# Leaving vacant rows out of the token gather of an expert block

## The chip, the cores and the metric

The kernel runs on one core of a Trainium2 chip. The metric is the time on the device in microseconds; lower is better. A core has five engines that run side by side: TensorE (PE) multiplies matrices, VectorE (DVE) and ScalarE (ACT) work elementwise, GpSimd (POOL) works elementwise more slowly and issues the gathers, SyncE (SP) issues plain transfers. The transfers of all of them run on the same 16 DMA engines.

## What is computed

A block of a hybrid encoder: a norm, attention and a short convolution, an output projection, and then a mixture of experts, with which the change has to do. Each of 1024 tokens picks two of 32 experts (`TOP_K = 2`), and its result is the weighted sum of theirs. The reference sorts the token slots by expert, pads each expert's share to whole blocks, and runs one block after the other:

```python
def hierarchical_moe(h, ...):
    ...
    dest = pad_start[se] + (jnp.arange(n_asg) - starts[se])
    ...
    xbuf = jnp.zeros((rows, d), h.dtype).at[dest].set(h[stok])
    ...
    def expert_block(args):
        xb, e = args
        return (jax.nn.silu(xb @ w_gate[e]) * (xb @ w_up[e])) @ w_down[e]
    ...
    y = ybuf[dest] * sw[:, None].astype(h.dtype)
    return jax.ops.segment_sum(y, stok, num_segments=n_tok)
```

Rows of `xbuf` that no token fills are computed but never read: `ybuf[dest]` takes only filled ones.

## The kernel before

The kernel works in stages with barriers between them: constants, norm and transpose, the mixers, the output projection, `route`, the experts, `combine`. The experts take from about 717 to 1307 us, half of a run.

`route` turns the router's logits into an order. The main part of the experts has 32 blocks (one per expert) of `BLK` = 96 rows; tokens beyond 96 for one expert go to overflow blocks behind them (`OVB` = 22, `NBLK` = 54). A chain of small VectorE operations, each waiting for the one before, finds block and row for each token slot. Two series of matmuls (L1151) then scatter the token's number, as lane (0 to 127) and tile (0 to 7), into a table of 96 rows by 55 blocks; VectorE joins the two into `row_tokens` = 128 x tile + lane (L1251, L1252). A row that no token fills gets 0, and so names token 0. At the end of this stage GpSimd clears the stage's semaphores one by one (L99), and all engines meet at a barrier.

`experts` is then called twice: with the tag m for the 32 main blocks and with the tag x for the overflow blocks, whose number is read from `over_expert` at run time; if it is zero the call does next to nothing. Per block:

- GpSimd copies the block's column of `row_tokens` into `ids` (L1372), waits for that copy, and gathers 96 rows of 1024 floats from `z2rows` in HBM into `xg` (L1374). There are two `xg` buffers. The gather for the block after the next one is issued as soon as TensorE has transposed the rows of the block before (semaphore `x_turned`). One gather more than there are blocks is issued (33), for the block behind the last.
- TensorE transposes the gathered rows (L1497); ScalarE (L1400) and VectorE (L1456) split them into a high and a low part.
- SP loads the weights in six pieces of 1 MB per expert (L1366) into six `raw` buffers, each as soon as the piece that was there has been split. ScalarE makes the high part `m_wh` (L1396), VectorE the low part `m_wl` = raw - high (L1452), into a ring of four.
- TensorE multiplies in three passes (high by high, low by high, high by low; L275 to L277): gate and up for this block, down for the block before. ScalarE applies silu, VectorE multiplies, the result is stored to `yrows` in HBM.

The first six weight pieces are loaded during `route`, so that the splits of the first expert can begin right at the barrier.

`combine` fetches the two result rows of each token from `yrows`, by `slot_of`, and adds them.

Of the kernel before, what the change touches and what calls it, by code (L numbers as in the profile page):

```python
# [18 lines left out]
ALU = mybir.AluOpType  # L19
# [3 lines left out]
SEQ, META, D = 1024, 16, 1024  # L23
# [11 lines left out]
BLK = 96  # L35
OVB = 2 * SEQ // BLK // 2 * 2 + 2
NBLK = NE + OVB
# [8 lines left out]
class Chain:  # L46
# [5 lines left out]
    def link(self, ins):  # L52
        ins.then_inc(self.sem, 1)
        self.n += 1
        self.eng.wait_ge(self.sem, self.base + self.n if self.off is None else self.off + (self.base + self.n))
# [10 lines left out]
def wait_apart(eng, sem, value, passed):  # L66


    eng.wait_ge(sem, value)  # L69
    eng.sem_inc(passed, 1)  # L70
# [1002 lines left out]
def route(c, nc, w_gate, w_up, w_down):  # L1073
# [3 lines left out]
    with ExitStack() as ctx:  # L1077
        f = lambda name, shape, dt=F32: c.sb(ctx, "r_" + name, shape, dt)
        iota_i = f("iota_i", [P, NE], I32)
        iota_e = f("iota_e", [P, NE])  # L1080
        lane_i, lane = f("lane_i", [P, 1], I32), f("lane", [P, 1])
# [17 lines left out]
        r2, ovs, full, isov, shift, blk, row, slot = (  # L1099
            f(n, [P, 2, NT]) for n in ("r2", "ovs", "full", "isov", "shift", "blk", "row", "slot"))  # L1100
# [3 lines left out]
        token_lane = f("token_lane", [P, 2 * NT, NBLK + 1], BF16)  # L1104
        token_tile = f("token_tile", [P, 2 * NT, NBLK + 1], BF16)
        lanes = f("lanes", [BLK, NBLK + 1])
        ovcmp = f("ovcmp", [P, OVB, NE])
        ove_f = f("ove_f", [P, OVB])
        pairs_f = f("pairs_f", [P, 1])
# [2 lines left out]
        p_lane = c.ps(ctx, "r_p_lane", [P, BANK])  # L1112
        p_tile = c.ps(ctx, "r_p_tile", [P, BANK])
        S = {n: c.sem("r_" + n) for n in ("made", "g_ready", "g_exp", "e_ready", "e_exp", "marked", "counted", "placed",
                                          "collected", "own")}
        tile4 = lambda ap: ap.rearrange("p t (g e) -> p t g e", e=EPG)
        with nc.Block() as block:
# [38 lines left out]
            def _(dve):  # L1156
                link = Chain(dve, S["own"]).link
                V = nc.vector
# [6 lines left out]
                ids = lambda n: iota_e[:, 0:n].rearrange("p (o e) -> p o e", o=1).to_broadcast([P, NT, n])  # L1165

                def first_of_max(values, top, eq, index, hot, n):
# [16 lines left out]
                                            op0=ALU.mult, op1=ALU.add))  # L1184
# [25 lines left out]
                for j in range(2):  # L1210
# [17 lines left out]
                link(V.scalar_tensor_tensor(out=row[:], in0=full[:], scalar=-float(BLK), in1=r2[:], op0=ALU.mult, op1=ALU.add))  # L1228
                link(V.tensor_tensor(in_row[:], along(row_f[:], BLK), spread(flat(row[:]), BLK), ALU.is_equal))
                link(V.tensor_tensor(in_block[:], along(block_f[:], NBLK + 1), spread(flat(blk[:]), NBLK + 1), ALU.is_equal))  # L1230
                link(V.tensor_scalar(token_lane[:], in_block[:], lane[:, 0:1], None, ALU.mult))
                tiles = iota_e[:, 0:NT].rearrange("p (o t z) -> p o t z", o=1, z=1).to_broadcast([P, 2, NT, NBLK + 1])
                V.tensor_tensor(token_tile[:].rearrange("p (j t) b -> p j t b", j=2),
# [14 lines left out]
                link(V.tensor_copy(c.over_expert[:, 1 + OVB:2 + OVB], pairs_f[0:1, :]))  # L1248

                dve.wait_ge(S["collected"], 1)  # L1250
                link(V.tensor_copy(lanes[:], p_lane[0:BLK, 0:NBLK + 1]))  # L1251
                link(V.scalar_tensor_tensor(out=c.row_tokens[:], in0=p_tile[0:BLK, 0:NBLK + 1], scalar=float(P),  # L1252
                                            in1=lanes[:], op0=ALU.mult, op1=ALU.add))

# [9 lines left out]
def experts(c, nc, tag, pairs, block0, w_gate, w_up, w_down):  # L1264
# [5 lines left out]
    with ExitStack() as ctx:  # L1270
        wh = [c.sb(ctx, f"{tag}_wh{s}", [P, UNIT], F32R) for s in range(RING)]
        wl = [c.sb(ctx, f"{tag}_wl{s}", [P, UNIT], F32R) for s in range(RING)]
        xg = [c.sb(ctx, f"{tag}_xg{s}", [BLK, D], F32) for s in range(2)]
        xh = [c.sb(ctx, f"{tag}_xh{s}", [P, KD * BLK], F32R) for s in range(2)]
        xl = [c.sb(ctx, f"{tag}_xl{s}", [P, KD * BLK], F32R) for s in range(2)]
        ids = [c.sb(ctx, f"{tag}_ids{s}", [BLK, 1], I32) for s in range(2)]
# [9 lines left out]
        py = c.ps(ctx, tag + "_py", [BLK, D])  # L1286
        S = {n: c.sem(f"{tag}_{n}") for n in ("w_hi", "w_lo", "unit_used", "x_turned", "x_hi", "x_lo",
                                              "silu_done", "h_done", "h_turned", "h_hi", "h_lo",
                                              "y_copied", "ids_ready", "passed")}
        raw_in = [c.sem(f"{tag}_raw_in{j}") for j in range(UNITS)] if dynamic else c.raw_in  # L1290
        gathered = [c.lasting_sem(f"{tag}_gathered{s}") for s in range(2)]
        stored = [c.sem(f"{tag}_stored{s}") for s in range(2)]
# [18 lines left out]
        def rounds(eng, step):  # L1311

            def prologue():
                step(0, 0, 0, FIRST)
                step(0, 1, 1, INNER)

            def inner(i):
                for u in range(2):
                    step(i, u, i * 2 + u, INNER)
            if not dynamic:  # L1320
                prologue()
                with eng.Fori(1, pairs) as i:
                    inner(i)
                step(pairs, 0, pairs * 2, CLOSING)
                return
            n = eng.value_load(c.over_expert[0:1, 1 + OVB:2 + OVB], min_val=0, max_val=OVB // 2)
            with eng.If(n > 0):
                prologue()
                with eng.If(n > 1):
                    with eng.Fori(1, n) as i:  # L1330
                        inner(i)
                with eng.Else():
                    eng.nop()
                step(n, 0, n * 2, CLOSING)
            with eng.Else():
                eng.nop()
# [12 lines left out]
        with nc.Block() as block:  # L1349
            @block.sync  # L1350
            def _(sp):
                def step(i, u, N, shift):
                    if dynamic:
                        e, behind = (None if drop else sp.value_load(c.over_expert[0:1, bass.ds(at, 1)], min_val=0, max_val=NE - 1)
                                     for at, drop in ((N + 1, shift == CLOSING), (N, shift == FIRST)))
                    else:
                        e, behind = N, N - 1
                    for kind in kinds(shift):
                        j = kind + shift
                        if not dynamic and (shift == FIRST or (isinstance(N, int) and N == 1 and j < 2)):  # L1360
                            continue
                        if not (shift == FIRST or (isinstance(N, int) and N == 1 and j < 2)):

                            sp.wait_ge(S["w_lo"], split(N, j - UNITS))
                        to, src = unit(raw[j], kind, behind if kind in DOWN else e, w_gate, w_up, w_down)
                        sp.dma_start(to, src).then_inc(raw_in[j], 16)  # L1366
                rounds(sp, step)

            @block.gpsimd
            def _(pool):  # L1370
                def gather(slot, column, n):
                    nc.gpsimd.tensor_copy(ids[slot][:], c.row_tokens[:, column]).then_inc(S["ids_ready"], 1)  # L1372
                    wait_apart(pool, S["ids_ready"], n, S["passed"])
                    nc.gpsimd.indirect_dma_start(out=xg[slot][:], out_offset=None, in_=c.z2rows[:, :],  # L1374
                                                 in_offset=bass.IndirectOffsetOnAxis(ap=ids[slot][:, 0:1], axis=0)
                                                 ).then_inc(gathered[slot], 16)

                def step(i, u, N, shift):
                    if shift == FIRST:
                        gather(0, slice(block0, block0 + 1), 1)  # L1380
                    if shift == CLOSING:
                        pool.wait_ge(gathered[0], i * 16 + 16)
                        return

                    pool.wait_ge(S["x_turned"], N + 1)
                    gather(1 - u, bass.ds(N + (block0 + 1), 1), N + 2)
                rounds(pool, step)
# [245 lines left out]
def program(nc, x, meta_tokens, attn_norm, w_in, b_forget, conv_w, mix_norm, w_out, ffn_norm, w_router_group,  # L1633
            b_router_group, w_router_expert, b_router_expert, w_gate, w_up, w_down, final_norm, out):
    with ExitStack() as ctx:
# [18 lines left out]
        with c.semaphores():  # L1654
            constants(c, nc, mix_norm)
            with ExitStack() as zctx:
                c.zh = c.sb(zctx, "zh", [P, KD, LP], F32R)
                c.zl = c.sb(zctx, "zl", [P, KD, LP], F32R)
                norm_and_transpose(c, nc, x, meta_tokens, attn_norm)
                mixers(c, nc, w_in, b_forget, conv_w)  # L1660
            output_projection(c, nc, x, w_out, ffn_norm, w_router_group, b_router_group, w_router_expert, b_router_expert)
            c.raw = [c.sb(ctx, f"raw{j}", [P, UNIT], F32) for j in range(UNITS)]
            c.raw_in = [c.lasting_sem(f"first_raw_in{j}") for j in range(UNITS)]
            route(c, nc, w_gate, w_up, w_down)
        with c.semaphores():
            experts(c, nc, "m", NE // 2, 0, w_gate, w_up, w_down)
            experts(c, nc, "x", None, NE, w_gate, w_up, w_down)
            combine(c, nc, final_norm, out)
# [23 lines left out]
```

## Time and profile before

| | us |
|---|---|
| median of 3 runs | 1387.9 |
| lowest and highest | 1386.5 to 1388.1 |
| the profiled execution | 1386.2 |
| span of its records, first to last instruction | 1384.4 |

| engine | busy, us | share of the span |
|---|---|---|
| TensorE | 1170.3 | 85% |
| VectorE | 875.0 | 63% |
| ScalarE | 738.4 | 53% |
| GpSimd | 146.9 | 11% |

The profile comes from one execution of its own. Its span runs from the first to the last instruction; the time of the execution contains a little more at both ends. A matmul's busy time is modelled from pipelined records, so an engine that looks busy all the time may still have room; the list of waits tells more. An idle time is put down to what ended it, by semaphore. For a DMA the page gives the time from its issue to the landing of its last byte.

### The profile page before, as it was taken

Reading aid. Unit: us, or ns where it says so; the run is one execution under the profiler, and the core shown is the slowest. Engines: PE = TensorE matmul, PEld = TensorE weight load, DVE = VectorE, ACT = ScalarE, POOL = GpSimd, SP = SyncE. Lnnn points to the kernel's source line nnn. Section 1 sums busy time; section 2 is a strip of 40 time slices with the busy share of each in tenths; the row PEclk is TensorE's granted clock in tenths of the full one; section 3 lists DMA queues with packets and bytes.
Section 4 is the critical chain, followed back from the end, with each engine's and each line's share of the span. In section 5 each row is a group of like instructions: output and inputs, shape, how many; then the busy total and the mean of one; then the engine's idle time right before and its main releaser. Section 6 shows DMA issues by size and latency. Waiting matters only on the chain. (4 is left out here: it accounts for less than half of the span.)

```text
span 1384.4 us, 18182 instructions
## 1 busy us (share of the span) xinstructions
PE 1170.3 (85%) x6126; PEld 914.2 (66%) x6126; DVE 875.0 (63%) x954; ACT 738.4 (53%) x850; POOL 146.9 (11%) x140
## 2 busy tenths in 40 slices
PE   3799999999999984999419999999999999999700
PEld 2498788879878873788316766666666666667500
DVE  4435634553554554423467888888888898888435
ACT  5334444353444434422116777777777777777322
POOL 0000000000000000101011111111111111110043
PEclk9999999999999996999659999999999999999955
DMA  3121110111111001744429999999999999999155
GB/s 132 39 78 47 32 31 15 46 46 30 46 31 46 1 17 45 252 145 162 163 104 337 385 393 397 391 393 392 392 394 396 390 401 401 394 390 392 72 181 212
DMA packets 78389, 284.10 MB, mean 205 GB/s; under 512 B 12249, under 2 KB 36825, under 8 KB 53777
## 3 DMA queue, kind: packets, MB, share of 16 engines
q1 hardware_dynamic: 66304, 241.04, 45.8%
q0 software_dynamic: 8464, 30.02, 7.1%
q10 hardware_dynamic: 3584, 12.58, 2.3%
q8 instruction: 19, 0.31, 0.1%
q14 instruction: 18, 0.14, 0.0%
HBM read 253.96 MB, written 29.66 MB: 205 GB/s over the span
## 5 line engine op out<-in xcount | busy, mean ns | idle before, releaser
L1452 DVE TENSOR_TENSOR m_wl<-raw,m_wh 128x2048 fp32r<-128x2048 f32 x192 | 437.2, 2289 | 87.9 <-ACT m_wh L1396 85.9
L1396 ACT ACTIVATE m_wh<-raw 128x2048 fp32r<-128x2048 f32 x192 | 367.7, 1918 | 149.4 <-PE m_py L277 50.7
L275 PE MATMUL m_py<-m_wh,m_hh 128*96 128x512 f32 x256 | 103.4, 404 | 8.1 <-DVE m_hl L1481 8.1
L275 PE MATMUL m_pg<-m_wh,m_xh 128*96 128x512 f32 x256 | 104.3, 407 | 6.0 <-DVE m_xl L1456 4.4
L289 PE MATMUL a_pj<-zl,a_wh 128*128 128x348 f32 (+1 forms) x416 | 106.3, 355 | 0.0
L289 PE MATMUL a_pj<-zh,a_wh 128*128 128x348 f32 (+1 forms) x416 | 106.2, 355 | 0.0
L289 PE MATMUL a_pj<-zh,a_wl 128*128 128x348 f32 (+1 forms) x416 | 105.0, 352 | 0.0
L275 PE MATMUL m_pu<-m_wh,m_xh 128*96 128x512 f32 x256 | 102.7, 401 | 0.0
L276 PE MATMUL m_py<-m_wl,m_hh 128*96 128x512 f32 x256 | 101.6, 397 | 0.0
L277 PE MATMUL m_pg<-m_wh,m_xl 128*96 128x512 f32 x256 | 101.6, 397 | 0.0
L276 PE MATMUL m_pg<-m_wl,m_xh 128*96 128x512 f32 x256 | 101.4, 396 | 0.0
L277 PE MATMUL m_pu<-m_wh,m_xl 128*96 128x512 f32 x256 | 101.0, 395 | 0.0
L277 PE MATMUL m_py<-m_wh,m_hl 128*96 128x512 f32 x256 | 101.0, 395 | 0.0
L276 PE MATMUL m_pu<-m_wl,m_xh 128*96 128x512 f32 x256 | 100.4, 392 | 0.0
L646 DVE TENSOR_TENSOR a_ptl<-a_pt,a_pth 128x512 fp32r<-128x512 f32 (+2 forms) x96 | 53.5, 557 | 63.8 <-ACT a_pth L515 46.0
L515 ACT ACTIVATE a_pth<-a_pt 128x512 fp32r<-128x512 f32 (+2 forms) x96 | 47.1, 491 | 80.2 <-PE a_pt L823 61.2
L1374 POOL DMA_INDIRECT m_xg<-z2rows,m_ids x33 | 83.4, 2529 | 27.6 <-POOL m_ids L1372 27.6
L289 PEld LDWEIGHTS a_pj<-zl,a_wh 128*128 128x128 f32 x416 | 70.3, 189 | 5.2 <-issue 1.4
L289 PEld LDWEIGHTS a_pj<-zh,a_wl 128*128 128x128 f32 x416 | 69.7, 188 | 4.3
L289 PEld LDWEIGHTS a_pj<-zh,a_wh 128*128 128x128 f32 x416 | 69.6, 190 | 3.5
L626 DVE CUSTOM_DVE_ANT_0 a_tp<-a_s,a_cb 128x144 f32<-128x144 f32 (+3 forms) x64 | 49.3, 771 | 32.4 <-PE a_s L723 28.2
L1372 POOL COPY m_ids<-row_tokens 96x1 int32 (+1 forms) x33 | 21.9, 663 | 448.4 <-PE m_px L1497 412.1
(265 smaller groups left out, 2137.7 us busy)
## 6 DMA issues: line engine op xcount, KB each, us to landing
raw<-in_w_gate_dram SPq DMA_DIRECT2D x64, 1024.0 KB, 7.9
raw<-in_w_up_dram SPq DMA_DIRECT2D x64, 1024.0 KB, 8.4
raw<-in_w_down_dram SPq DMA_DIRECT2D x64, 1024.0 KB, 7.4
a_raw<-in_w_in_dram SPq DMA_DIRECT2D x24, 512.0 KB, 3.9
yrows<-m_ys ACTq DMA_DIRECT2D x32, 384.0 KB, 7.9
yrows<-o_blank POOLq DMA_DIRECT2D x22, 384.0 KB, 4.5
a_cb<-negcum SPq DMA_DIRECT2D x8, 520.0 KB, 3.7
n_x<-in_x_dram SPq DMA_DIRECT2D x8, 512.0 KB, 3.2
```

What stands on the lines that cost most here:

```text
L275: nc.tensor.matmul(out, xh, wh, start=first, stop=False)
L276: nc.tensor.matmul(out, xh, wl, start=False, stop=False)
L277: return nc.tensor.matmul(out, xl, wh, start=False, stop=last)
L289: mm = nc.tensor.matmul(out, w[:, k, 0:m], z[:, k, at:at + n], start=n_pass == 0, stop=n_pass == PASSES - 1)
L515: ins = nc.scalar.activation(pth[:, tiles[0]:tiles[-1] + 1, cols], pt[:, 0:len(tiles) * P].rearrange("p (t q) -> p t q", q=P), ACT.Copy)
L626: link(nc.vector.tensor_tensor_reduce(tp[s % 2][:, 0:w], s3[:, 0:w], cb[:, 0:w], 1.0, NEG, ALU.add, ALU.max, top[:, s:s + 1]))
L646: ins = nc.vector.tensor_tensor(ptl[:, kt, cols], pt[:, 0:len(tiles) * P].rearrange("p (t q) -> p t q", q=P), pth[:, kt, cols].bitcast(F32 ...
L1372: nc.gpsimd.tensor_copy(ids[slot][:], c.row_tokens[:, column]).then_inc(S["ids_ready"], 1)
L1374: nc.gpsimd.indirect_dma_start(out=xg[slot][:], out_offset=None, in_=c.z2rows[:, :], in_offset=bass.IndirectOffsetOnAxis(ap=ids[slot][:, 0 ...
L1396: nc.scalar.activation(wh[s][:], raw[j][:], ACT.Copy).then_inc(S["w_hi"], 1)
L1452: nc.vector.tensor_tensor(wl[s][:], raw[j][:], wh[s][:].bitcast(F32), ALU.subtract).then_inc(S["w_lo"], 1)
```

## The change

```diff
@@ route
+        vacant = f("vacant", [BLK, NBLK + 1])
...
                 link(V.tensor_tensor(in_block[:], along(block_f[:], NBLK + 1), spread(flat(blk[:]), NBLK + 1), ALU.is_equal))
+                link(V.tensor_scalar(lane[:], lane[:], 1.0, None, ALU.add))
                 link(V.tensor_scalar(token_lane[:], in_block[:], lane[:, 0:1], None, ALU.mult))
...
                 dve.wait_ge(S["collected"], 1)
-                link(V.tensor_copy(lanes[:], p_lane[0:BLK, 0:NBLK + 1]))
+                link(V.tensor_scalar(vacant[:], p_lane[0:BLK, 0:NBLK + 1], 0.5, 2.0 * SEQ, ALU.is_lt, ALU.mult))
+                link(V.scalar_tensor_tensor(out=lanes[:], in0=p_lane[0:BLK, 0:NBLK + 1], scalar=-1.0,
+                                            in1=vacant[:], op0=ALU.add, op1=ALU.add))
@@ experts
-                                              "y_copied", "ids_ready", "passed")}
+                                              "y_copied", "ids_ready", "blanked", "passed")}
...
                     nc.gpsimd.indirect_dma_start(out=xg[slot][:], out_offset=None, in_=c.z2rows[:, :],
-                                                 in_offset=bass.IndirectOffsetOnAxis(ap=ids[slot][:, 0:1], axis=0)
-                                                 ).then_inc(gathered[slot], 16)
+                                                 in_offset=bass.IndirectOffsetOnAxis(ap=ids[slot][:, 0:1], axis=0),
+                                                 bounds_check=SEQ - 1, oob_is_err=False).then_inc(gathered[slot], 16)
 
                 def step(i, u, N, shift):
                     if shift == FIRST:
+                        for slot in range(2):
+                            nc.gpsimd.memset(xg[slot][:], 0.0).then_inc(S["blanked"], 1)
+                        wait_apart(pool, S["blanked"], 2, S["passed"])
                         gather(0, slice(block0, block0 + 1), 1)
```

The lanes are scattered as lane + 1, so that a row without a token shows as 0 and can be told from lane 0. Such a row gets 2 x 1024 added, which makes its index larger than the last token's. The gather is given 1023 as its bound and told not to treat a larger index as an error: it leaves that row out. The row of `xg` then keeps what it held; so that this is a number the first time, both buffers are filled with zeros ahead of the first gather.

On GpSimd this stands at the start of the first `experts` call. Before:

```order
L1369 UNCONDITIONAL_BRANCH [waits barrier_Pool_Activation_PE_DVE_SP_gather]
L1372 COPY m_ids<-row_tokens 96x1
L1374 DMA m_xg<-z2rows,m_ids 96x1024 [waits m_ids_ready]
L1372 COPY m_ids<-row_tokens 96x1 [waits m_x_turned]
L1374 DMA m_xg<-z2rows,m_ids 96x1024 [waits m_ids_ready]
```

and now, with `m_xg` the buffers of gathered rows, `m_ids` the index column, and line numbers moved by four:

```order
L1373 UNCONDITIONAL_BRANCH [waits barrier_Pool_Activation_PE_DVE_SP_gather]
L1385 MEMSET m_xg 96x1024 x2
L1376 COPY m_ids<-row_tokens 96x1 [waits m_blanked]
L1378 DMA m_xg<-z2rows,m_ids 96x1024 [waits m_ids_ready]
L1376 COPY m_ids<-row_tokens 96x1 [waits m_x_turned]
L1378 DMA m_xg<-z2rows,m_ids 96x1024 [waits m_ids_ready]
```

The two memsets and a wait for both of them have come ahead of the first index copy; what follows keeps its order.

## Rows read from the trace of the kernel before

**Rows 1.** Stretches: busy us (count) per engine, granted clock, DMA share, GB/s.

```profile
core 0: us, PE busy (x) PEld busy (x) DVE busy (x) ACT busy (x) POOL busy (x), PEclk, DMA share, GB/s
1000.00:1100.00 100.00, 99.75 (x471) 69.80 (x470) 88.66 (x51) 78.03 (x57) 20.04 (x12) 1.00 1.01 396
```

**Rows 2.** All waits of TensorE, 715 to 1310 us: total us, times, longest us.

```profile
PE m_px L1497 <- DMA m_xg<-z2rows,m_ids: 13.6, 1, 13.6
PE m_py L275 <- DVE m_hl L1481: 8.1, 1, 8.1
PE m_pg L275 <- DVE m_xl L1456: 4.4, 2, 2.5
```

**Rows 3.** Timeline of the experts' start: start us, us, what (idle before, releaser).

```profile
716.96 0.18 POOL L1372 COPY m_ids<-row_tokens 96x1 int32<-96x1 int32 x1 [36.29 <-POOLq L95]
...
718.08 0.97 POOL L1374 DMA_INDIRECT m_xg<-z2rows,m_ids  x1 [0.95 <-POOL m_ids L1372]
...
719.14 4.49 DVE L1452 TENSOR_TENSOR m_wl<-raw,m_wh 128x2048 fp32r<-128x2048 f32 x2 [9.45 <-ACT m_wh L1396]
720.11 2.14 POOL L1374 DMA_INDIRECT m_xg<-z2rows,m_ids  x1 [0.85 <-POOL m_ids L1372]
721.46 2.53 SPq L1366 DMA_DIRECT2D raw<-in_w_up_dram  x2
...
722.33 1.54 PE L1497 MATMUL m_px<-ident,m_xg 96*128 96x96 f32 x8 [13.64 <-DMA m_xg<-z2rows,m_ids]
...
725.76 0.74 PE L275 MATMUL m_pg<-m_wh,m_xh 128*96 128x512 f32 x1 [1.89 <-DVE m_xl L1456]
```

**Rows 4.** DMA issues on the page: count, KB each, median us to landing.

```profile
raw<-in_w_gate_dram SPq DMA_DIRECT2D x64, 1024.0 KB, 7.9
...
m_xg<-z2rows,m_ids POOLq DMA_INDIRECT x33, 10.4
```

**Rows 5.** Timeline of VectorE at the end of the routing.

```profile
708.46 0.15 DVE L1244 TENSOR_SCALAR r_pairs_f<-r_ovend 128x1 f32<-128x1 f32 x1
708.65 0.17 DVE L1245 TENSOR_TENSOR r_ovcmp<-r_pairs_f,r_iota_e 128x12 f32<-128x12 f32 x1
...
709.23 0.21 DVE L1251 COPY r_lanes<-r_p_lane 96x55 f32<-96x55 f32 x1
709.48 0.21 DVE L1252 SCALAR_TENSOR_TENSOR row_tokens<-r_p_tile,r_lanes 96x55 int32<-96x55 f32 x1
```

**Rows 6.** GpSimd's memsets: by form (busy us, mean ns), and timeline of the constants.

```profile
L939 POOL MEMSET o_blank<- 96x1024 f32 x1 | 0.9, 947 | 545.2 <-POOLq L389 545.2
...
1.37 0.20 POOL L124 MEMSET ones_bf<- 128x128 bf16 x1
1.51 0.21 POOL L124 MEMSET ident_bf<- 128x128 bf16 x1
1.95 0.29 POOL L127 TENSOR_SCALAR_AFFINE_SELECT ident<-ident 128x128 f32<-128x128 f32 x1 [0.23 <-POOL ident_bf L124]
```

**Rows 7.** GpSimd's index copies by form: busy us, mean ns, idle before.

```profile
L1372 POOL COPY m_ids<-row_tokens 96x1 int32 x30 | 21.3, 711 | 410.5 <-PE m_px L1497 410.5
...
L1372 POOL COPY m_ids<-row_tokens 96x1 int32<-96x1 int32 x3 | 0.6, 184 | 38.0 <-POOLq L95 36.3 <-PE m_px L1497 1.7
```

**Rows 8.** Issue to landing of the first gather, then of the second.

```profile
DMA to landing us min/median/max: 4.2/4.2/4.2
...
DMA to landing us min/median/max: 8.4/8.4/8.4
```

**Rows 9.** Timeline of one expert in the steady stage, and its gather's landing.

```profile
1005.47 0.82 PE L1497 MATMUL m_px<-ident,m_xg 96*128 96x96 f32 x8
...
1008.00 2.72 POOL L1374 DMA_INDIRECT m_xg<-z2rows,m_ids  x1 [0.82 <-POOL m_ids L1372]
...
1023.46 0.82 PE L1497 MATMUL m_px<-ident,m_xg 96*128 96x96 f32 x8
...
DMA to landing us min/median/max: 10.4/10.4/10.4
```

**Rows 10.** The semaphore clears of line 99: ns min/median/max, first and last start.

```profile
L99 POOLq EVENT_SEMAPHORE_RANGE_CLEAR  x151: 37/38/47, 710.1 to 1384.0; - x151
```

## What I predicted

> **What bounds the kernel now.** I read the stretches first. Between 1000 and 1100 us TensorE is busy 99.75 of 100 us at full granted clock, while the DMA engines too show a share of 1.01 and 396 GB/s [rows 1]. Two resources look full, so busy shares do not decide; the waits do. The list of TensorE's waits from 715 to 1310 us, the whole expert stage, has three lines: 13.6 us for the first gather, 4.4 us for the low part of x of the first two experts, 8.1 us at the closing step [rows 2]. In between, for some 30 experts, TensorE never waits for a weight or for a gathered row. One expert takes 18.0 us (the transposes of gathered rows begin at 1005.47 and again at 1023.46 [rows 9]), and that is TensorE's own time. So the stage is bound by TensorE; the DMA engines only keep pace. What counts for the end is when TensorE starts its first expert, because all that follows is a chain without slack.
>
> What starts it is the next view, the timeline from 717 to 726 us [rows 3]. GpSimd leaves the barrier and copies the first indices at 716.96, issues the first gather at 718.08, and its rows land in time for the transposes at 722.33. The first product follows at 725.76. Nothing else was needed at 722.33: the wait is the gather's [rows 2].
>
> **What the change takes away.** Each weight matrix half is loaded 64 times in 1 MB pieces, 2 for each of 32 experts [rows 4], so no overflow block ran and every one of 2048 token slots (1024 tokens, 2 experts each) sits in the 32 main blocks. The 33 gathers [rows 4] fetch 33 x 96 = 3168 rows, so 1120 of them are vacant: 1120 x 4 KB = 4.59 MB, at 396 GB/s 11.6 us of transfer. On the path that sets the end it is worth nothing after the first block: a gather of the steady stage is issued at 1008.00, lands 10.4 us later at 1018.4, and is read at 1023.46 [rows 9]. It has 5.1 us to spare already, and landing sooner frees nobody. What hides it is TensorE's 18 us for an expert. Only the first gather is on the path. The reference's routing, worked out on its inputs, gives expert 0 65 tokens, so 31 of 96 rows go: 31 x 4 KB = 0.127 MB, 0.3 us at 396 GB/s. I take -0.3 us.
>
> **VectorE's tail of the routing.** The added lane + 1 (128x1) is like the scale of the pairs, which begins at 708.46 and lets the next begin at 708.65: 0.19 us. The vacancy test (96x55 out of PSUM) is like the copy of the lanes, 709.23 to 709.48: 0.25 us [rows 5]. The copy that becomes a two-input operation keeps its size; the operation behind it, of that very kind and shape, took 0.21 us as the copy did [rows 5]. This chain ends last before the barrier, so everything later moves by 0.44 us.
>
> **GpSimd ahead of the first gather.** Two memsets of 96x1024 f32 now stand there, both of them before the wait, though only one buffer is needed by the first gather. The same shape was filled once in this kernel: 947 ns [rows 6]. Two are 1.9 us. The added wait for them: after the constants' last memset (1.51 + 0.21) the next GpSimd operation began 0.23 us later, at 1.95 [rows 6]. Behind this wait on GpSimd are the index copy, the gather and the second gather; TensorE waits for the first of them. Together 2.1 us, and the index copy would start at 716.96 + 0.44 + 1.9 + 0.23 = 719.53.
>
> **What that delay runs into.** VectorE's first two weight splits (m_wl) run from 719.14 for 4.49 us [rows 3]; they are moved by 0.44 only, to 719.58. Before, the first gather's instruction ended at 719.05, just ahead of them, and the second gather's did not. Its instruction, begun at 720.11, took 2.14 instead of 0.97 us and ended at 722.25: 0.86 us after the first split ended (719.14 + half of 4.49 = 721.39) [rows 3]. Index copies take 711 ns on average in the steady stage, where they meet these splits, and 184 ns in the three at the start that did not [rows 7]. So GpSimd's reading instructions stand still while a split runs. The Trainium skill says the same ("SBUF — State Buffer", section "Who interferes with whom"): a VectorE instruction with two SBUF inputs contends with a GpSimd one that reads SBUF, not with one that only writes it, and the second to issue is blocked fully. By that rule the memsets cost their plain time and the index copy and the gather do not; the trace agrees for the reads (711 against 184 ns), and no run so far shows a memset beside a split. The sum does not need it.
>
> Now the first gather stands where the second stood. Its copy starts 0.05 us ahead of the split, a near tie; its instruction would begin 1.12 us after the copy (718.08 - 716.96), at 720.65, wait for the first split to end at 721.83, and end 0.86 us later, at 722.69, instead of 719.05.
>
> The second price is the landing. The first gather landed 4.24 us after its issue (722.32), 3.27 us after its instruction's end, with the DMA engines empty. The second landed 8.4 us after its issue, at 728.5, 6.26 us after its instruction's end, because SP's first weight reload was issued at 721.46 [rows 3, 8]. In the changed kernel that reload goes out at 721.90, 0.79 us ahead of the gather's end, just as it did for the second gather (722.25 - 721.46 = 0.79). The bounds are 3.27 and 6.26 us; I take 6.26, as the place is the same. Landing: 722.69 + 6.26 - 0.3 = 728.65, against 722.33: **6.3 us**. This includes the 0.44 and the memsets.
>
> **Edits at nothing or nearly.** Two more semaphores are cleared at the end: a clear takes 38 ns on record [rows 10], so two are 0.1 us. The bounds check itself is not in this trace. From below: a gather without vacant rows may be issued a little sooner, not by more than the 0.97 us that the instruction takes. From above: it can lengthen each gather by up to the 5.1 us of spare time without touching the steady stage. At the first block it counts fully, from -0.97 to, say, another 0.97 us (the instruction twice). I take 0, since a per-row test is small work beside an instruction that has to build a descriptor for each row.
>
> **Sum.** 6.3 + 0.1 = 6.4 us. The profiled execution took 1386.2 us (span 1384.4), so it would take 1392.6; against the median of 1387.9 that is **1394.3 us**, 0.46% slower.
>
> **The rivals.**
> Copy loses the tie. If the index copy is issued after the first split has begun, it waits to 721.87, the gather's instruction begins 0.94 us later and meets the second split, which ends at about 724.1; its end is 724.95, the landing 724.95 + 6.26 - 0.3 = 730.9. That is 8.6 + 0.1 us: 1396.6. For it: the margin is 0.05 us. Against: two memsets back to back overlap a little (the constants' begin 0.14 us apart and take 0.20).
> Blocked, but not queued. If the reload does not hold the gather up, the landing is 722.69 + 3.27 - 0.3 = 725.7, 3.3 + 0.1 us: 1391.3. Against it stands the second gather's 8.4 us.
> Neither. If GpSimd's instruction is not held either: issue at 720.65, landing 4.24 - 0.3 later, 724.6, 2.3 + 0.1 us: 1390.3, within 0.2%. Against: 2.14 us beside the split.
> Transfers are the bound (the other side). If the DMA engines at 1.01 set the stage's pace [rows 1], 4.59 MB less is 11.6 us less, and 6.4 later at the start: 1387.9 - 5.2 = 1382.7. It decides from the point where TensorE waits for a load; the list has no such wait [rows 2]. The Trainium skill's sentence for it is "HBM is almost always your end-to-end bottleneck" ("SBUF — State Buffer", section "A bandwidth-pool intuition that's wrong (but worth ruling out)"); by that rule the saving would reach the end, and here the waits speak against it.
> The check is dear. If it adds more than 5.1 us to every gather, TensorE waits in each of 31 blocks; at 6 us that is 31 x 0.9 = 28 us more, 1422. No row shows it.
> If the rows are fetched all the same, only the 0.3 us is lost: 1394.6, inside the forecast.
>
> **How the numbers follow.** The forecast gets 0.48, the lost tie 0.22, blocked but not queued 0.10, neither 0.09, transfers the bound 0.05, a dear check 0.06. The range takes the first three, 0.80: from 1391.3 less 1 us for the spread of the runs (1386.5 to 1388.1) to 1396.6 plus the same and 0.7 for a longer check: 1390.3 to 1398.3. A change of 0.2%, 2.8 us, is about what a measurement of this kernel can tell from none. Faster has 0.05; the same 0.14 ("neither", and half of "blocked but not queued", which lies at 3.4 us); slower 0.81.
>
> **What would show it.** Two memsets of about 0.95 us at GpSimd's start; a first gather instruction of over 1.5 us beside m_wl, landing over 6 us after its issue; the first transposes at about 728.6; TensorE without waits afterwards and 18.0 us an expert; some 4.6 MB less on the software DMA queue. It would be wrong if TensorE waits for gathers in the steady stage, if an expert takes less than 18.0 us, or if the first gather is issued before the first split.

## The result, and the profile after

The changed kernel takes 1394.2 us (median of 11 runs, 1390.6 to 1398.9) against 1387.9 us before (11 runs, 1386.5 to 1389.9). The ratio is 1.0045, with a 95% interval of 1.0032 to 1.0058: slower by some 6 us. The forecast was 1394.3, with a range of 1390.3 to 1398.3. The profiled execution took 1393.5 us, span 1391.8 us.

The start of the experts after the change, as [rows 3] show it before (timeline: start us, us, what):

```profile
717.49 1.83 POOL L1385 MEMSET m_xg<- 96x1024 f32 x2 [36.72 <-POOLq L95]
...
719.51 0.18 POOL L1376 COPY m_ids<-row_tokens 96x1 int32<-96x1 int32 x1 [0.18 <-POOL m_xg L1385]
719.67 4.49 DVE L1459 TENSOR_TENSOR m_wl<-raw,m_wh 128x2048 fp32r<-128x2048 f32 x2 [9.42 <-ACT m_wh L1403]
720.72 2.17 POOL L1378 DMA_INDIRECT m_xg<-z2rows,m_ids  x1 [1.03 <-issue]
721.99 2.53 SPq L1370 DMA_DIRECT2D raw<-in_w_up_dram  x2
...
729.22 1.54 PE L1504 MATMUL m_px<-ident,m_xg 96*128 96x96 f32 x8 [20.21 <-DMA m_xg<-z2rows,m_ids]
```

The two memsets take GpSimd from 717.49 to 719.32. The first gather's instruction begins behind VectorE's first split (719.67) and takes 2.17 us instead of 0.97. Its landing, by the answer on its tile:

```profile
DMA to landing us min/median/max: 8.5/8.5/8.5
```

It was 4.2 us [rows 8]. The transposes begin 6.9 us later than before (729.22 against 722.33), and nothing after that makes it good: from there to the end of the span it is 662.6 us, 662.1 before. TensorE's longer idle time adds no price of its own here: in the five us from its first product the granted clock is 0.50, its lower level of 1.2 GHz, in both kernels (725.70 to 730.70 before, 732.60 to 737.60 now).

All waits of TensorE in the expert stage, as in [rows 2], and a stretch as in [rows 1]:

```profile
PE m_px L1504 <- DMA m_xg<-z2rows,m_ids: 20.2, 1, 20.2
PE m_py L275 <- DVE m_hl L1488: 8.2, 1, 8.2
PE m_pg L275 <- DVE m_xl L1463: 4.4, 2, 2.5
...
1000.00:1100.00 100.00, 99.69 (x468) 69.35 (x467) 88.29 (x51) 77.74 (x58) 16.86 (x10) 1.00 1.00 385
```

One line of the waits has changed, that of the first gather, from 13.6 to 20.2 us. In the steady stage fewer bytes move (385 GB/s against 396) in the same time; TensorE is as busy as before. The software queue on the page shows what was left out:

```profile
DMA packets 78388, 279.51 MB, mean 201 GB/s; under 512 B 13368, under 2 KB 37944, under 8 KB 53776
...
q0 software_dynamic: 8464, 25.44, 6.0%
```

Before:

```profile
DMA packets 78389, 284.10 MB, mean 205 GB/s; under 512 B 12249, under 2 KB 36825, under 8 KB 53777
...
q0 software_dynamic: 8464, 30.02, 7.1%
```

So 4.58 MB are gone, and no packet of the queue is. On the whole page the packets under 512 bytes rose by 1119, next to the 1120 vacant rows. All packets together are 78388 in some executions and 78389 in others; between two executions with 78388 the small ones rose by 1120 (12248 in a second execution of the kernel before).

### The profile page after: what moved, and what is told of

Read it like the earlier page. It is cut to its first block and busy times, and to the rows that moved or that the text cites. A ratio compares the mean times of both kernels' runs of the same rounds, so it can differ in the third digit from the quotient of the medians.

```text
span 1391.8 us, 18222 instructions
## 1 busy us (share of the span) xinstructions
PE 1170.5 (84%) x6126; PEld 914.6 (66%) x6126; DVE 875.2 (63%) x956; ACT 738.2 (53%) x850; POOL 148.3 (11%) x142
## 2 busy tenths in 40 slices
DMA packets 78388, 279.51 MB, mean 201 GB/s; under 512 B 13368, under 2 KB 37944, under 8 KB 53776
## 3 DMA queue, kind: packets, MB, share of 16 engines
q0 software_dynamic: 8464, 25.44, 6.0%
```

## The experiments

The theory is that of the prediction: the loss is one of order at the start. The memsets put the first gather's instruction behind the first split, and with it its transfer behind the first weight reload. The rivals: leaving rows out costs by itself; a delay at the start adds only itself; transfers bound the stage.

**The first two gathers whole, no memsets.** Those two fetch 96 rows, so both buffers hold numbers without a fill; the other 31 gathers leave vacant rows out.

```diff
-                link(V.tensor_scalar(vacant[:], p_lane[0:BLK, 0:NBLK + 1], 0.5, 2.0 * SEQ, ALU.is_lt, ALU.mult))
+                link(V.tensor_scalar(vacant[:, 0:2], p_lane[0:BLK, 0:2], 0.5, 1.0, ALU.is_lt, ALU.mult))
+                link(V.tensor_scalar(vacant[:, 2:], p_lane[0:BLK, 2:NBLK + 1], 0.5, 2.0 * SEQ, ALU.is_lt, ALU.mult))
...
-                        for slot in range(2):
-                            nc.gpsimd.memset(xg[slot][:], 0.0).then_inc(S["blanked"], 1)
-                        wait_apart(pool, S["blanked"], 2, S["passed"])
+                        if dynamic:
+                            for slot in range(2):
+                                nc.gpsimd.memset(xg[slot][:], 0.0).then_inc(S["blanked"], 1)
+                            wait_apart(pool, S["blanked"], 2, S["passed"])
```

> Edit: the changed kernel without the two memsets; the first two gathers fetch all 96 rows (their vacant rows name token 0 again, by one more small VectorE operation of about 0.2 us), the other 31 gathers leave vacant rows out as before. Theory (the loss is the order at the start: memsets, then the split, then the reload ahead of the first gather): the first gather is issued about 1.1 us after the barrier, ahead of the first split, and lands 4.2 us later; the time is 1387.9 + 0.44 + 0.2 + 0.1 = 1388.6 us. Rival (leaving rows out costs by itself, in the check or in the tiny packets): the time stays near 1394. Rival (transfers bound the stage): over 4 MB less with no delay at the start gives some 10 us less than before, 1378.

Measured: 1389.1 us (12 runs), ratio to before 1.0015 (1.0006 to 1.0024). Its timeline:

```profile
719.24 1.05 POOL L1379 DMA_INDIRECT m_xg<-z2rows,m_ids  x1 [1.03 <-issue]
720.19 4.49 DVE L1461 TENSOR_TENSOR m_wl<-raw,m_wh 128x2048 fp32r<-128x2048 f32 x2 [9.42 <-ACT m_wh L1405]
...
723.50 1.54 PE L1506 MATMUL m_px<-ident,m_xg 96*128 96x96 f32 x8 [14.16 <-DMA m_xg<-z2rows,m_ids]
```

With the gather ahead of the split again, 5 of the 6 us are gone, while 25.71 MB (not 30.02) pass through the software queue. So 31 checked gathers with vacant rows cost nothing that shows, and 4.3 MB less bring nothing. This ends both the rival that leaving rows out costs the loss and the one that transfers bound the stage. What remains, 0.6 to 2.4 thousandths, is 0.8 to 3.3 us. The longer routing tail is about 0.6 us of it, and from the index copy to the transposes it is 5.46 us, 5.37 before; the rest, if there is any, is not explained by a run.

**The memsets alone.** The kernel before, with the two memsets and their wait; all gathers fetch 96 rows, without a check.

```diff
                     if shift == FIRST:
+                        for slot in range(2):
+                            nc.gpsimd.memset(xg[slot][:], 0.0).then_inc(S["blanked"], 1)
+                        wait_apart(pool, S["blanked"], 2, S["passed"])
                         gather(0, slice(block0, block0 + 1), 1)
```

> Edit: the kernel before, with only the two memsets and the wait for them put ahead of the first gather; every gather still fetches 96 rows. Theory: the memsets alone move the first gather's instruction behind the first split and its transfer behind the first weight reload; it lands at about 728.5 instead of 722.3 us and the time is 1387.9 + 6.2 = 1394.1 us. Rival (the memsets cost only their own time, and leaving rows out costs the rest): 1387.9 + 2.1 = 1390.0 us.

Measured: 1394.2 us, ratio 1.0043 (1.0030 to 1.0056), the whole loss with no row left out. Its timeline:

```profile
722.18 4.49 DVE L1455 TENSOR_TENSOR m_wl<-raw,m_wh 128x2048 fp32r<-128x2048 f32 x2 [9.42 <-ACT m_wh L1399]
723.15 2.18 POOL L1374 DMA_INDIRECT m_xg<-z2rows,m_ids  x1 [0.95 <-POOL m_ids L1372]
724.50 2.53 SPq L1366 DMA_DIRECT2D raw<-in_w_up_dram  x2
...
731.42 1.54 PE L1500 MATMUL m_px<-ident,m_xg 96*128 96x96 f32 x8 [19.65 <-DMA m_xg<-z2rows,m_ids]
```

This execution reached the experts later (the memsets begin at 720.01), so what counts is the distance: 11.4 us from the memsets to the transposes, against 11.7 in the changed kernel and 5.4 from the index copy to the transposes before. The gather was in flight for 8.2 us.

**The reload after the gather.** The changed kernel; SP issues its first reload only when the first gather has landed.

```diff
+                        if not dynamic and isinstance(N, int) and N == 1 and j == 2:
+                            sp.wait_ge(gathered[0], 16)
                         to, src = unit(raw[j], kind, behind if kind in DOWN else e, w_gate, w_up, w_down)
```

> Edit: the changed kernel, with SP's first weight reload waiting until the first gather has landed. Theory: the gather's instruction still ends at 722.9 us, held by the first split, but the transfer meets empty DMA engines and lands 3.3 us after that less the vacant rows, at about 725.9 instead of 729.2; time 1394.2 - 3.3 = 1390.9 us, and no wait of TensorE for a weight. Rival (the landing is long because the splits hold up the building of the descriptors, whatever else is in flight): landing stays at 729, time 1394.

Measured: 1391.9 us (12 runs), ratio 1.0022 (1.0013 to 1.0030). Its timeline:

```profile
722.46 2.17 POOL L1380 DMA_INDIRECT m_xg<-z2rows,m_ids  x1 [1.03 <-issue]
...
728.00 1.54 PE L1506 MATMUL m_px<-ident,m_xg 96*128 96x96 f32 x8 [17.25 <-DMA m_xg<-z2rows,m_ids]
728.03 0.81 SPq L1372 DMA_DIRECT2D raw<-in_w_up_dram  x2
```

The instruction is held as long as before (2.17 us), but the landing now comes 5.5 us after the issue, not 8.5: the reload was worth 3.0 us of the landing, as expected 3.3. In time it is 2.2 us by the medians, 1 us under the expectation. TensorE's waits have no new line, and from the transposes to the end it is 662.4 us, as in the changed kernel (662.6).

**The splits after the gather's issue.** The changed kernel; GpSimd counts a semaphore up behind the first gather, and ScalarE's first split waits for it.

```diff
                         gather(0, slice(block0, block0 + 1), 1)
+                        pool.sem_inc(S["issued"], 1)
...
                     act.wait_ge(raw_in[j], N * 16 + (16 if j >= 2 else 0))
+                    if not dynamic and isinstance(N, int) and N == 0 and j == 2:
+                        act.wait_ge(S["issued"], 1)
```

> Edit: the changed kernel, with ScalarE's first weight split waiting until GpSimd has issued the first gather, so that neither VectorE's first split nor the reload behind it is there yet. Theory: the gather's instruction takes 1.0 instead of 2.17 us (begin about 720.7), lands 4 us after its issue, at about 724.7 instead of 729.2; the splits begin 4 us later, so the first product waits for VectorE's low part of x behind two splits, at about 729.3 instead of 732.7; time 1394.2 - 3.5 = 1390.7 us. Rival (the gather is slow through its own bounds check): instruction still over 2 us, landing still 8 us after issue, time 1394 or more.

Measured: 1389.5 us (11 runs), ratio 1.0019 (1.0011 to 1.0028). Its timeline:

```profile
721.18 3.71 ACT L1406 ACTIVATE m_wh<-raw 128x2048 fp32r<-128x2048 f32 x2 [30.49 <-POOLq L1388]
721.30 1.05 POOL L1378 DMA_INDIRECT m_xg<-z2rows,m_ids  x1 [1.03 <-issue]
...
723.12 4.49 DVE L1462 TENSOR_TENSOR m_wl<-raw,m_wh 128x2048 fp32r<-128x2048 f32 x2 [12.28 <-ACT m_wh L1406]
...
725.33 1.54 PE L1507 MATMUL m_px<-ident,m_xg 96*128 96x96 f32 x8 [15.74 <-DMA m_xg<-z2rows,m_ids]
```

The checked gather with its vacant rows takes 1.05 us when no split is there, and lands 4.0 us after its issue. VectorE's first split begins 0.77 us behind the end of the gather's instruction; ScalarE's wait had ended at 721.18, just ahead of that instruction's record. Both prices are gone; what is left of the start is the memsets: 7.25 us from them to the transposes against 5.37 from the index copy before. I had expected the first product to be held by the two splits until about 729.3, the time 1390.7; it came at 728.8, and the time was 1.2 us better.

**A third memset.** Another 96x1024 fill (of a buffer that is written later) ahead of the first gather.

```diff
-                        for slot in range(2):
-                            nc.gpsimd.memset(xg[slot][:], 0.0).then_inc(S["blanked"], 1)
-                        wait_apart(pool, S["blanked"], 2, S["passed"])
+                        for buf in (*xg, ys[0]):
+                            nc.gpsimd.memset(buf[:], 0.0).then_inc(S["blanked"], 1)
+                        wait_apart(pool, S["blanked"], 3, S["passed"])
```

> Edit: the changed kernel with a third memset of 96x1024 (of a buffer that is written later anyway) ahead of the first gather. Theory (the index copy and the gather stand still while a split runs): the copy now comes at about 720.4, inside the first split, and ends with it at 721.9; the gather's instruction begins at about 723 inside the second split and ends at about 725.1 instead of 722.9; landing 731 to 733 instead of 729.2; time 1394.2 + 2 to 4 = 1396 to 1398 us. Rival (a delay adds only itself): 1394.2 + 0.95 = 1395.1 us, copy 0.2 us long.

Measured: 1399.6 us (5 runs), ratio 1.0087 (1.0072 to 1.0101). Its timeline:

```profile
721.23 4.49 DVE L1459 TENSOR_TENSOR m_wl<-raw,m_wh 128x2048 fp32r<-128x2048 f32 x2 [9.42 <-ACT m_wh L1403]
721.96 1.60 POOL L1376 COPY m_ids<-row_tokens 96x1 int32<-96x1 int32 x1 [0.18 <-POOL m_ys L1385]
...
724.59 2.05 POOL L1378 DMA_INDIRECT m_xg<-z2rows,m_ids  x1 [1.03 <-issue]
...
733.55 1.54 PE L1504 MATMUL m_px<-ident,m_xg 96*128 96x96 f32 x8 [22.98 <-DMA m_xg<-z2rows,m_ids]
```

0.95 us more work cost 5.4 us of time by the medians. The index copy comes inside the first split and ends with it (723.56; the split's first half ends at 721.23 + 2.25 = 723.48); the instruction then meets the second split. ScalarE's first two splits had ended by 723.00, so it is VectorE's split that holds the instruction. From the memsets to the transposes it is 14.5 us instead of 11.7: 2.8 us, within the 2 to 4 that I expected, are the price at this place. The profiled execution is 4.4 us longer than that of the changed kernel, and 1.6 us of these are that it reached the experts later (719.05 against 717.49). Why the medians of the two lie 5.4 us apart, the runs do not show. A delay does not add only itself.

**One memset ahead.** The second buffer is filled behind the first gather.

```diff
-                        for slot in range(2):
-                            nc.gpsimd.memset(xg[slot][:], 0.0).then_inc(S["blanked"], 1)
-                        wait_apart(pool, S["blanked"], 2, S["passed"])
+                        nc.gpsimd.memset(xg[0][:], 0.0).then_inc(S["blanked"], 1)
+                        wait_apart(pool, S["blanked"], 1, S["passed"])
                         gather(0, slice(block0, block0 + 1), 1)
+                        nc.gpsimd.memset(xg[1][:], 0.0).then_inc(S["blanked"], 1)
+                        wait_apart(pool, S["blanked"], 2, S["passed"])
```

> Edit: the changed kernel with only the first buffer filled ahead of the first gather; the second buffer is filled after it. Theory: the copy comes at 718.6, the gather's instruction at 719.75, some 0.1 us after the first split has begun at 719.67, so it is held until that ends all the same and ends at 722.8; half the memset time gains nothing, landing about 729, time 1394 us. If the instruction just gets ahead of the split it takes 1.0 us, ends at 720.7 ahead of the reload and lands near 723.5: time 1388.7 us. Rival (a delay adds only itself): 1393.2 us.

Measured: 1393.6 us (5 runs), ratio 1.0043 (1.0029 to 1.0057). Its timeline:

```profile
720.72 4.50 DVE L1460 TENSOR_TENSOR m_wl<-raw,m_wh 128x2048 fp32r<-128x2048 f32 x2 [9.42 <-ACT m_wh L1404]
720.87 3.06 POOL L1378 DMA_INDIRECT m_xg<-z2rows,m_ids  x1 [1.03 <-issue]
...
730.51 1.54 PE L1505 MATMUL m_px<-ident,m_xg 96*128 96x96 f32 x8 [20.46 <-DMA m_xg<-z2rows,m_ids]
```

The instruction begins 0.15 us behind the split and so takes 3.06 us, as long as the split lets it. Half of the memset time gained nothing that the runs can tell. The time alone does not decide against the rival's 1393.2 us; the trace does: from the first memset to the transposes it is 12.0 us, not less than the 11.7 of the changed kernel.

**The same kernels once more,** to see why the changed kernel's runs lie further apart.

> The changed kernel unaltered, one more profiled execution. Its runs lie further apart (1390.6 to 1398.9 us) than those of the kernel before (1386.5 to 1389.9). Theory: the first gather now meets the reload, and its landing differs from execution to execution (7 to 10 us after issue); from the first transposes to the end it is 662 us each time. Rival: the landing is the same each time, about 8.5 us, and the difference lies elsewhere, ahead of the barrier or behind the first transposes.

> As after_again1: theory, the first gather's landing differs between executions; rival, it is 8.5 us again and the difference lies elsewhere.

> The kernel before unaltered, one more profiled execution, beside after_again1 and after_again2. Both theories: the first gather lands 4.2 us after its issue, and the rest from the first transposes to the end is 662 us.

Measured: 1392.5, 1395.4 and, before, 1388.2 us, one execution each. The issue of the first gather and the transposes in the two of the changed kernel, the first above, the second below:

```profile
720.36 2.17 POOL L1378 DMA_INDIRECT m_xg<-z2rows,m_ids  x1 [1.03 <-issue]
...
728.64 1.54 PE L1504 MATMUL m_px<-ident,m_xg 96*128 96x96 f32 x8 [19.99 <-DMA m_xg<-z2rows,m_ids]
```

```profile
722.10 2.17 POOL L1378 DMA_INDIRECT m_xg<-z2rows,m_ids  x1 [1.03 <-issue]
...
730.74 1.54 PE L1504 MATMUL m_px<-ident,m_xg 96*128 96x96 f32 x8 [20.35 <-DMA m_xg<-z2rows,m_ids]
```

Issue to transposes is 8.3 and 8.6 us, as in the first profile (8.5): the theory for the spread fell. What differs most between these three is when the experts are reached at all (memsets at 717.14, 717.49 and 718.87).

The stretch behind, which I had expected at 662 us each time, is not the same either. From the first transposes to the end it is 663.9 us in the second execution of the kernel before and 662.9 in the longer one of the changed kernel, against 662.1 to 662.6 in the three others. In these two the granted clock falls to its lower level (1.2 of 2.4 GHz) once more, and is 0.66 in the mean of five us (742.50 to 747.50 and 750.70 to 755.70), where the three others have 1.00 at the same distance from the first transposes; the products take 0.63 instead of 0.39 us meanwhile. In all five TensorE was idle for 2.5 us shortly before, for the second expert's low part of x. What makes the clock fall in some executions only stays open. The profiles with the memsets alone and with a third memset have 0.66 there too.

The kernel before shows something else in its second profile:

```profile
719.39 2.36 POOL L1372 COPY m_ids<-row_tokens 96x1 int32<-96x1 int32 x1
719.43 4.49 DVE L1452 TENSOR_TENSOR m_wl<-raw,m_wh 128x2048 fp32r<-128x2048 f32 x2 [9.42 <-ACT m_wh L1396]
```

Here the second gather's index copy, 0.04 us ahead of the split, lost and took 2.36 us; in the first profile, 0.08 us ahead, it took 0.20. There this is harmless: the second gather's rows are not read before 739.12. In the changed kernel the first gather's copy is 0.16 us ahead; it won in all three profiles. Whether it loses in the runs of 1396 to 1399 us stays open: no profile caught one.

## Why the prediction was right, step by step

- **TensorE bounds the stage, 4.59 MB less is worth nothing.** Right. 4.58 MB are gone from the queue, and the transposes of ten experts further on, by the answer on their tile, lie as far off as before: 904.8 to 1084.9 us with the change, 180.1 for ten, 18.0 each. The experiment with whole first gathers shows it without the delay.
- **The spare time of a steady gather, 5.1 us.** Misread, and too small. A gather is issued when the rows of one block have been transposed and brings those of the block after the next: the one issued at 1008.00 is read at 1041.35, not at 1023.46, so it has 22.9 us to spare. This makes the case of the first bullet stronger and leaves the sum as it is. The rival "the check is dear" was priced too high by it: 6 us more for a gather would still have been hidden, as GpSimd too sits idle for 13.6 us in each expert.
- **VectorE's tail, 0.44 us.** The added operations, by the timeline:

```profile
704.21 0.15 DVE L1232 TENSOR_SCALAR r_lane<-r_lane 128x1 f32<-128x1 f32 x1
704.40 0.68 DVE L1233 TENSOR_SCALAR r_token_lane<-r_in_block,r_lane 128x880 bf16<-128x880 f32 x1
...
709.55 0.21 DVE L1253 TENSOR_SCALAR r_vacant<-r_p_lane 96x55 f32<-96x55 f32 x1
709.79 0.21 DVE L1254 SCALAR_TENSOR_TENSOR r_lanes<-r_p_lane,r_vacant 96x55 f32<-96x55 f32 x1
```

  0.19 and 0.24 us from start to start, as the rows of like shape had said [rows 5].
- **Memsets and wait, 2.1 us.** 1.83 and 0.18. The index copy came at 719.51, foreseen 719.53.
- **Held by the split.** Right: begin 720.72 (720.65 foreseen), 2.17 us, end 722.89 (722.69). Of the 0.2 us, 0.09 are that the split itself came later (719.67, foreseen 719.58). The other 0.11 go with the check, which the sum had at nothing: from the split's end (719.67 + 2.25 = 721.92) to the instruction's end it is 0.97 us, not 0.86; with the memsets alone, without a check, 0.90. From the copy's start to the instruction's it is 1.21 us, not 1.12, but that is hidden, as the end hangs on the split.
- **Behind the reload, 6.26 us less 0.3.** Right in kind, a little short: 729.22 - 722.89 = 6.33, and 6.1 and 6.5 in the two further executions. The 0.3 us for 31 rows did not come. With the memsets alone and whole rows it is 731.42 - 725.33 = 6.09. Without the reload no saving shows either: from the instruction's end to the transposes it is 3.0 us (splits held back) and 3.4 (reload held back) with the vacant rows left out, and 3.1 to 3.3 with whole rows (the kernel before, twice, and whole first gathers).
- **The sum.** 6.9 us at the transposes where 6.3 were foreseen: 0.2 from the instruction's end and 0.37 from the landing. Between the medians it is 6.3; between the profiled executions 7.3. The kernel's spread does not let these be told apart, so the agreement with 1394.3 to 0.1 us is in part luck.
- **The rivals.** "Lost tie" was priced at 1396.6; with the third memset its like took 1399.6. By the trace it was some 1.0 us dearer than I had it: 12.3 us from the first split's start to the transposes (721.23 to 733.55), where the rival had 11.3, nearly all of the difference in the landing. "Blocked, but not queued" was made by holding the reload back: 1391.9 for 1391.3. "Neither" was made by holding the splits back: 1389.5 for 1390.3.

None of the versions that I ran is faster than the kernel before. The form with the lowest median is the one whose first two gathers are whole, 1389.1 us; it is slower by 0.15% with nothing gained, and the runs do not tell it from the one with the splits held back (1389.5).

## What to carry to other kernels

Look for the waits of the engine that does the work before counting the bytes that a change saves: here the DMA engines were full in the steady stage and TensorE still never waited for them there, so 15% of the software queue's bytes were worth nothing. Count every operation that is put ahead of the first transfer of a stage, and look at what the neighbours start in the meantime: two fills of 0.95 us cost 6 us, because the transfer lost its place ahead of a VectorE operation and of a 1 MB load. Where a buffer only has to hold some number, let the first transfers fill it whole rather than clear it on the engine that issues them.

## What I had not expected

- A row that the bounds check leaves out still has its packet, as far as the counts show: 8464 packets in the software queue with and without 1120 such rows, and 1119 or 1120 more under 512 bytes on the whole page. With the first two gathers whole, 1053 more are under 512 bytes and 4.31 MB are gone, which is 1052 rows. The check makes the gather's instruction 1.05 instead of 0.97 us long when it runs undisturbed.
- Being first by a little is not enough: an index copy that began 0.04 us ahead of VectorE's split was held for 2.36 us, one 0.08 us ahead took 0.20.
- The Trainium skill ("SBUF — State Buffer", section "Who interferes with whom") says that a VectorE instruction with two SBUF inputs does not contend with a GpSimd instruction that only writes SBUF. The runs agree: in the kernel with one memset ahead, the second fill lies inside VectorE's second split (the first two run from 720.72 to 725.22). It takes as long as a fill without a split beside it (0.95), and the two splits take 4.50 us, as elsewhere (4.49):

```profile
723.94 0.96 POOL L1387 MEMSET m_xg<- 96x1024 f32 x1
```
